# A two-network kernel on one Trainium2 core: the first block's steps in another order, and the last pair of output tiles behind the last weighted sums

## Chip, core and metric

The kernel runs on one core of a Trainium2 chip. The metric is the device time of one execution in microseconds (us). The engines are named as in the profile: PE (TensorE, matrix products; PEld its weight loads), DVE (VectorE), ACT (ScalarE), POOL (GpSimd, which here issues the indirect gathers), SP (SyncE, which issues the other DMAs).

## What is computed

Two networks in a row on 512 tokens of width 1024, in f32. The first puts 16 meta tokens in front; attention in four heads (two softmaxes each, the second subtracted) and a gated recurrence in four heads run side by side on one normed input, and their concatenation goes through `w_out`. Its feed-forward part chooses 16 of 16384 experts for each of 8 heads and token, from two lists of 128 key scores, and gathers a row of `u` and a row of `v` for each. The second network is a stick-breaking attention and a spatial gating, with gates and one output product.

```python
a = rmsnorm(h, mix_norm_w)                        # h: 16 meta tokens, then x
aq, ak, av, rq, rf, ri, rg = split(a @ w_in)
att = diff_attention(aq, ak, av, ...)             # p[0] - lam * p[1], causal
rec = hgrn2(rq, rf, ri, rg, lb, rec_norm_w)       # state per chunk of 64 tokens
h = (h + concat([att, rec]) @ w_out)[16:]
q = rmsnorm(h, ffn_norm_w) @ peer_w_query         # 8 heads x 2 x 128
experts, gates = top16(top16(q0 @ k0) + top16(q1 @ k1))
hid = gelu(u[experts] . xb) * gates
x = rmsnorm(h + hid . v[experts], final_norm_w)
x = x + (sigmoid(g_a) * (y_a @ w_up_a) + sigmoid(g_b) * (y_b @ w_up_b)) @ w_out_2
return rmsnorm(x, final_norm_g_2)
```

## The kernel before

The tokens are four blocks of 128. Block 3 is cut in two halves of 64 tokens for the second network, numbers 4 and 5 (`HALVES`). One Python list, `PLAN`, holds every step of the program as a tuple such as `("us", 0, 2)`; the programs of PE, ACT, DVE and SP each walk that list in order and issue their share of each step, so a row of the list sets the order on all of them, and nothing is reordered on the chip. The list is made of the steps of `opening_rows` (block 0's first network up to `w_out`), `opening_keys` (its key scores and the choice of experts), 256 ticks in which the gathers, dots, gelu and weighted sums of the experts run beside the other blocks' steps, `late_rows` (the second network of block 2 and half 4, spread over the last ticks) and `last_rows` (half 5). The gathers, 512 of 128 rows and 8 KB a row, can begin when the first head's choice is done.

Names of steps in the opening: `ak`, `aq`, `rf`, `rq` are four tiles each of the input product, done by columns; `ri`, `av`, `rg` four each by rows; `rotk`, `rotq` the rotation of keys and queries; `us` a head's two score products, `ue` its maxima (DVE) and exps (ACT), `uw` its weights (DVE), `ut` their transposition, `uv` the weighted sum of values; `fs`, `f`, `fq`, `f2` the forget gates; `lx`, `ly`, `lm` the preparation and the masked product of one of four levels of the recurrence; `kd`, `ke`, `kdt` the decayed keys and their transposition; `st` the products with the state; `r1` to `r3` and `a1` to `a3` the norms and the transposition of the two halves of the mixed rows; `out` the tiles of `w_out` (two column halves, four parts: 0 and 1 are fed by the attention, 2 and 3 by the recurrence); `xt` the transposition of the result for the query product `wq`, and `sc`, `tk` the key scores and the choice.

A weight tile is 512 KB. SP loads the tiles in the order in which the list uses them into four slots (`wbuf`), and waits for PE to be done with a slot before it fills it again. Results lie in eight PSUM banks: three `pa`, taken in turn and emptied by ACT; three `pb`, taken in turn and emptied by DVE; two `py`, which hold the experts' weighted sums and, in the opening, the sums of `out`.

In the opening as it is (lines 217 to 225) the recurrence's tiles `rf`, `rq` come first, then `ak`, `aq` with the levels between, then the pairs of `ri` and `av`. Only then begin the heads: a head's scores take two `pa` banks, and the causal mask is added to them by two products with `tri` on PE; the transposed weights take a third `pa` bank that ACT copies. The heads' steps alternate with the end of the recurrence and with the first `out` tiles, parts 2 and 3 ahead of 0 and 1.

The 16 meta rows of `ri` and `av` are products of their own in one shared bank (lines 1244 to 1246): for each pair of tiles two products a tile, all four accumulated into two groups of partitions, one for each of the two tiles.

```python
rows_ = [mm(meta[32 * m:32 * m + NM, :], src[:, 2 * i + k, P:], first_tile[m][:, k, :],
            i + k == 0, i == 3 and k == 1) for m in range(2)]
```

At the end `late_rows` (line 343) puts the eight tiles of `wo`, the second network's output product of block 2 and half 4, as four pairs behind the dots of ticks 252 to 255; the last pair stands ahead of the weighted sums of the last tick. `last_rows` then begins with `hu`: DVE copies the half's sums from `py` and multiplies them (`half_rows_up`), ACT works out their scale, PE transposes, DVE writes the columns; then PE does `q2r`, the first input tiles of the last half.

## Time and profile before

| what | us |
|---|---|
| median of 3 runs (lowest, highest) | 1907.61 (1905.46, 1907.68) |
| the profiled execution | 1902.93 |
| its span, first to last instruction | 1901.1 |
| PE busy in the span | 1493.0 (79%) |
| DVE, ACT, POOL busy | 1343.7, 681.4, 594.2 |
| from PE's first weight product to the copy of the first key scores | 13.1 to 135.8 |
| from the first gather to the last half's start | 147.6 to 1812 |

The mean granted clock of PE is 0.87 of full speed. The core's 16 DMA engines move 729.82 MB, 384 GB/s over the span; the gathers' queue holds 69.2% of their time and SP's queue 26.1%. In the chain of work that ended last PE has 35%, DMA 30%, DVE 22%. Lines such as L1170 are lines of the kernel; L1170 is the one place where every product is issued and L1643 the one for ACT's operations, so there the names tell the steps apart: `out<-in` by the program's buffers, with partitions x elements. `area`, `uv_rows`, `small`, `an` are SBUF buffers that hold many things in turn; before the gathers start, `uv_rows` (their ring) holds the opening's values.

### The profile page before, as it was taken

How to read it: one execution, taken by the hardware profiler on the slowest of the kernel's cores; microseconds unless marked ns; L12 is line 12 of the kernel's file. 1: busy time of each engine (PE TensorE's matmuls, PEld its weight loads, DVE VectorE, ACT ScalarE, POOL GpSimd, SP SyncE). 2: the span in 40 equal slices, each digit the busy share in tenths (PEclk: the TensorE clock that was granted, in tenths of full speed). 3: DMA queues.
4: the chain of work that ended last, by engine and by line, in shares of the span. 5: the costliest groups of instructions: out<-in, count | busy, mean ns of one | idle time of the engine just before them, and what ended most of it. 6: DMA issues, size and time to landing. Idle time of an engine off the chain costs nothing.

```text
span 1901.1 us, 27886 instructions
## 1 busy us (share of the span) xinstructions
PE 1493.0 (79%) x10478; PEld 791.1 (42%) x10478; DVE 1343.7 (71%) x3627; ACT 681.4 (36%) x1296; POOL 594.2 (31%) x530
## 2 busy tenths in 40 slices
PE   7986787657787876777379988878786767999987
PEld 7555453225454543235045433323232533444354
DVE  4347787966789889875777678996778576744433
ACT  3223433324344266231332123532133246642144
POOL 1003332433232344433434333343233342323100
PEclk9988997579898988789589989569997957999999
DMA  7649999999998999999999999999999999999997
GB/s 226 209 128 400 416 417 418 421 418 417 413 412 354 386 417 393 380 420 415 421 396 411 418 417 417 349 378 418 418 418 411 397 420 382 417 383 393 396 345 288
DMA packets 129384, 729.82 MB, mean 384 GB/s; under 512 B 14817, under 2 KB 16513, under 8 KB 63713
## 3 DMA queue, kind: packets, MB, share of 16 engines
q0 software_dynamic: 74304, 537.80, 69.2%
q1 hardware_dynamic: 54944, 190.23, 26.1%
q8 instruction: 83, 1.36, 0.3%
q14 instruction: 53, 0.43, 0.1%
HBM read 725.88 MB, written 2.10 MB: 383 GB/s over the span
## 4 chain that ended last, share of the span: by engine, by line
PE 35%; DMA 30%; DVE 22%; ACT 6%; issue 5%; POOL 2%; SPq 0%; DVEq 0%; POOLq 0%; ACTq 0%
DMA uv_rows<-in_peer_uv,small 25%; PE pa L1170 19%; PE pb L1170 8%; DVE uv_rows L2378 7%; PE py L1170 7%; DMA wbuf<-in_wt 4%; ACT area L1643 2%; ACT L1637 2%; POOL uv_rows L2676 2%; DMA xrep<-in_wt 1%; DVE tk L2388 1%; DVE tk L2389 1%; DVE area L2530 1%; DVE small L2365 1%; ACT small L1643 1%
## 5 line engine op out<-in xcount | busy, mean ns | idle before, releaser
L2676 POOL DMA_INDIRECT uv_rows<-in_peer_uv,small x512 | 586.1, 1145 | 1188.8 <-PE py L1170 966.6
L2378 DVE CUSTOM_DVE_ANT_0 uv_rows<-uv_rows,xrep 128x1024 f32<-128x1024 f32 x512 | 614.6, 1222 | 181.6 <-DMA uv_rows<-in_peer_uv,small 178.3
L1170 PE MATMUL py<-uv_rows,tk 64*32 64x512 f32 (+1 forms) x5120 | 342.3, 618 | 285.0 <-DVE tk L2389 284.5
L1170 PE MATMUL pa<-wbuf,area 128*128 128x512 f32 (+3 forms) x1152 | 367.8, 521 | 17.4 <-DMA wbuf<-in_wt 10.6
L1643 ACT ACTIVATE small<-small 128x2 f32<-128x2 f32 (+5 forms) x338 | 73.0, 217 | 825.2 <-DVE small L2378 787.4
L1637 ACT ACT_TABLE_LOAD x254 | 325.9, 1283 | 5.4 <-DVE small L2558 1.0
L1170 PE MATMUL pa<-area,wbuf 128*128 128x256 f32 (+2 forms) x1280 | 239.4, 346 | 21.3 <-issue 10.8
L1170 PEld LDWEIGHTS py<-uv_rows,tk 64*32 64x32 f32 x5120 | 71.7, 115 | 433.7 <-DVE tk L2389 381.0
L1170 PEld LDWEIGHTS pa<-wbuf,area 128*128 128x128 f32 (+2 forms) x1152 | 151.0, 173 | 230.4 <-issue 201.1
L1170 PEld LDWEIGHTS pa<-area,wbuf 128*128 128x128 f32 x1280 | 204.9, 201 | 78.4 <-issue 42.0
L1643 ACT ACTIVATE area<-pa 128x512 f32<-128x512 f32 (+8 forms) x240 | 88.2, 394 | 222.9 <-PE pa L1170 210.7
L1170 PE MATMUL pb<-wbuf,area 128*128 128x512 f32 (+1 forms) x376 | 146.7, 568 | 13.0 <-issue 5.3
L2388 DVE TENSOR_TENSOR tk<-small 128x2 f32<-128x2 f32 x256 | 41.5, 162 | 138.8 <-ACT small L1643 97.5
L1170 PE MATMUL pb<-area 128*128 128x128 f32 (+14 forms) x522 | 100.6, 369 | 1.9 <-ACT area L1643 1.1
L1170 PEld LDWEIGHTS pb<-wbuf,area 128*128 128x128 f32 (+1 forms) x376 | 58.2, 183 | 100.2 <-issue 87.1
L1643 ACT ACTIVATE area<-area 128x512 f32<-128x512 f32 (+4 forms) x103 | 65.8, 645 | 35.6 <-DVE area L2170 25.2
L1170 PEld LDWEIGHTS pa<-xnT,wbuf 128*128 128x128 f32 x512 | 66.1, 210 | 25.7 <-issue 19.3
L1170 PE MATMUL pa<-xnT,wbuf 128*128 128x128 f32 x512 | 70.7, 298 | 4.4 <-DMA wbuf<-in_wt 2.2
L1170 PEld LDWEIGHTS pb<-area 128*128 128x128 f32 (+4 forms) x522 | 63.1, 196 | 24.8 <-issue 19.3
L1170 PEld LDWEIGHTS pa<-area 128*128 128x128 f32 (+4 forms) x400 | 54.0, 213 | 32.3 <-issue 23.6
L1170 PE MATMUL pa<-area 128*128 128x128 f32 (+5 forms) x400 | 64.1, 316 | 1.8 <-DVE area L2209 0.8
L2389 DVE TENSOR_TENSOR tk<-small,tk 128x64 f32<-128x64 f32 x256 | 57.6, 225 | 8.9
(289 smaller groups left out, 1259.6 us busy)
## 6 DMA issues: line engine op xcount, KB each, us to landing
wbuf<-in_wt SPq DMA_DIRECT2D x301, 512.0 KB, 8.4
uv_rows<-in_wt SPq DMA_DIRECT2D x35, 512.0 KB, 8.2
uv_rows<-in_peer_uv,small POOLq DMA_INDIRECT x512, 13.6
wbuf<-in_skT SPq DMA_DIRECT2D x11, 256.0 KB, 7.9
h<-in_x SPq DMA_DIRECT2D x4, 512.0 KB, 7.0
out<-h SPq DMA_DIRECT2D x3, 512.0 KB, 7.8
area<-in_finw SPq DMA_DIRECT2D x2, 512.0 KB, 10.1
h<-in_wt SPq DMA_DIRECT2D x2, 512.0 KB, 14.3
```

Source lines behind the costliest of these rows:

```text
L1170: return nc.tensor.matmul(o, l, r, start=start, stop=stop, skip_group_check=True)
L1637: nc.scalar.preload_act_table_set(TABLES[func])
L1643: return nc.scalar.activation(dst, src, func, **more)
L2365: V.tensor_scalar(gate[to, cols], gexps[tok, g % 2, s_::TG], gsum[tok, g % 2, 1:2], None, ALU.mult)
L2378: last = V.tensor_tensor_reduce(uv_rows[:, n % RING, 0:D], uv_rows[:, n % RING, 0:D], xrep[:, b % 2, tokens_of(n), :], 1.0, 0.0, ALU.mult, ...
L2388: step(V.tensor_tensor(wcol[:, k % 2, :], dots[:, at:at + BATCH], gates, ALU.mult))
L2389: V.tensor_tensor(mix_w[k % 2], token_mask.unsqueeze(1).broadcast_to([P, BATCH, Q]), wcol[:, k % 2, :].unsqueeze(2).broadcast_to([P, BATCH ...
L2530: step(V.tensor_tensor_scan(rcs[:, 0:wide][:, ::-1], seg2[:, 0:wide], soft[:, 0:wide][:, ::-1], 0.0, ALU.mult, ALU.add))
L2676: nc.gpsimd.indirect_dma_start(uv_rows[:, n % RING, :], None, t["peer_uv"], bass.IndirectOffsetOnAxis(ap=expert_ids[:, c:c + 1].bitcast(U3 ...
```

## The change

It does four things. The opening's steps stand in a new order: keys and queries first, then `rf`, then the heads' scores, weights and transpositions between the `rq` tiles, the levels and the pairs of `ri` and `av`; then `rg`, all four weighted sums, the last level, and `out` with the attention's parts first. The scores of block 0 lie in the two `py` banks, one pair for all heads, and DVE adds the causal mask; the transposed weights go to `pb` banks and are copied by DVE. The meta rows' products of a pair of tiles get four groups of partitions instead of two, and the halves are added afterwards, by ACT's copies and two additions on DVE. The transposition `xt` of block 0 is cut in two, `xh`, the first ahead of the last `out` tile. At the end the last pair of `wo` tiles goes from `late_rows` into `last_rows`, behind the last weighted sums: the step `hu` is cut into `hv` (what DVE and ACT do with the rows) and `hu` (the transpositions and DVE's columns), and the pair stands between.

```diff
-    rows = [[("n0", b)], [("norm1", b)], rf, [("fs", g)], rq[0:2], [("lam",)], rq[2:4], [("f", b)], [("fq", g)]]
-    rows += [ak[0:1], [("f2", b), ("lx", b, 0)], ak[1:3], [("ly", b, 0)], ak[3:4], [("lx", b, 1), ("lm", b, 0), ("rotk", g)]]
-    rows += [aq[0:1], [("ly", b, 1)], aq[1:3], [("lx", b, 2), ("lm", b, 1)], aq[3:4], both(0), [("ly", b, 2), ("rotq", g)]]
-    rows += [both(1), [("lx", b, 3), ("lm", b, 2)], both(2), [("ly", b, 3), ("kd", b)], both(3), [("lm", b, 3), ("ke", b)]]
-    rows += [us(0), rg, [("uw", b, 0)], [("ut", b, 0)], us(1), [("kdt", b), ("uv", b, 0), ("uw", b, 1), ("st", b)]]
-    rows += [[("ut", b, 1)], us(2), [("r1", b), ("uv", b, 1), ("uw", b, 2), ("r2", b)], [("ut", b, 2)], us(3)]
-    rows += [[("r3", b), ("uv", b, 2), ("uw", b, 3)], out(0, 2, 3), [("ut", b, 3)], [("uv", b, 3)], out(1, 2, 3)]
-    return rows + [[("a1", b), ("a2", b), ("a3", b)], out(0, 0, 1), out(1, 0, 1)]
+    rows = [[("n0", b)], [("norm1", b)], [("lam",)], ak, aq[0:1], [("rotk", g)], aq[1:4], rf[0:1], [("rotq", g)], rf[1:4], [("fs", g)]]
+    rows += [us(0), [("f", b)], rq[0:2], [("uw", b, 0)], us(1), [("f2", b)], rq[2:4], [("ut", b, 0), ("fq", g)]]
+    rows += [[("uw", b, 1)], [("lx", b, 0)], us(2), both(0), [("ut", b, 1), ("ly", b, 0)], [("uw", b, 2)], [("lx", b, 1)]]
+    rows += [us(3), [("lm", b, 0), ("ut", b, 2)], both(1), [("ly", b, 1)], [("uw", b, 3)], [("lx", b, 2), ("lm", b, 1), ("ut", b, 3)]]
+    rows += [both(2), [("ly", b, 2)], [("lx", b, 3), ("lm", b, 2)], both(3), [("ly", b, 3), ("kd", b)]]
+    rows += [rg, [("uv", b, hh) for hh in range(HA)], [("a1", b)], [("lm", b, 3), ("ke", b)], [("a2", b)], [("kdt", b), ("a3", b)], [("st", b), ("r1", b)]]
+    rows += [out(0, 0, 1), out(1, 0, 1), [("r2", b), ("r3", b)], out(0, 2, 3), out(1, 2), [("xh", b, 0)], out(1, 3)]
+    return rows
...
-    steps = [("xt", 0), ("xn", 0), ("x2", 0)] + first + choose(0, 0, 1, 2, 3) + second + choose(0, 4, 5) + [("x3", 0)]
+    steps = [("xh", 0, 1), ("xn", 0), ("x2", 0)] + first + choose(0, 0, 1, 2, 3) + second + choose(0, 4, 5) + [("x3", 0)]
...
-    put(FIRST_HALF, ("ldhalf",), ("hu", h))
+    put(FIRST_HALF, ("ldhalf",), ("hv", h), ("hu", h))
...
-    for i, pair in enumerate(pairs_of(tiles("wo", g, 0) + tiles("wo", g, 1))):
+    for i, pair in enumerate(pairs_of(tiles("wo", g, 0) + tiles("wo", g, 1))[:-1]):
...
-    rows = [[("hu", b)], tiles("q2r", g), tiles("k2r", g), [("qt", b)], tiles("v2", g), [("kt", b)]]
+    rows = [[("hv", b)], tiles("wo", POST[1], 1)[2:], [("hu", b)], tiles("q2r", g), tiles("k2r", g), [("qt", b)], tiles("v2", g), [("kt", b)]]
...
-                return [psum_a[n % RA] for n in range(A_AT[s] - use(s)[0], A_AT[s])]
+                return psum_y
...
-                if s == ("rf", (0,), 3):
+                if s == ("ak", (0,), 3):
...
-                        rows_ = [mm(meta[32 * m:32 * m + NM, :], src[:, 2 * i + k, P:], first_tile[m][:, k, :],
-                                    i + k == 0, i == 3 and k == 1) for m in range(2)]
-                    rows_[0].then_inc(w_done, 1)
-                    rows_[1].then_inc(*((a_full, 1) if i == 3 else (w_done, 1)))
+                        for m in range(2):
+                            at = 32 * (2 * k + m)
+                            last = mm(meta[at:at + NM, :], src[:, 2 * i + k, P:], first_tile[m][:, k, :], i == 0, i == 3)
+                            if k:
+                                last.then_inc(*((a_full, 1) if m and i == 3 else (w_done, 1)))
...
-                    last = mm(psum_y[c][:, :], inputs_of((0,))[:, 2 * i + k, 0:P], w[:, k, :], i == 2 and k == 0, i == 1 and k == 1)
+                    last = mm(psum_y[c][:, :], inputs_of((0,))[:, 2 * i + k, 0:P], w[:, k, :], i + k == 0, i == 3 and k == 1)
...
-                bank, full = (b_bank, b_full) if b else (a_bank, a_full)
-                parts = [bank(), bank()]
+                if b == 0:
+                    if hh:
+                        pe.wait_ge(first_exps, hh)
+                    for part in range(2):
+                        rows_ = slice(DH * part, DH * (part + 1))
+                        last = mm(psum_y[part][:, 0:end], q[rows_, hh, 0:P], kT[rows_, hh, 0:end], True, True)
+                    last.then_inc(first_scores, 1)
...
+                if b == 0:
+                    ps = b_bank()
+                    nc.tensor.transpose(ps[0:NM, 0:P], ww[:, 0:NM], ident)
+                    nc.tensor.transpose(ps[:, P:2 * P], ww[:, NM:NM + P], ident).then_inc(b_full, 1)
+                    return
                 ps = a_bank()
...
+                fn(v[0:NM, 4, :], ps[32:32 + NM, :], ACT.Copy)
+                fn(meta_parts[0:NM, 0, :], ps[64:64 + NM, :], ACT.Copy)
+                empty(meta_parts[0:NM, 1, :], ps[96:96 + NM, :])
...
+                    dve.wait_ge(first_scores, hh + 1)
                     banks = score_banks(b, hh)
+                    for part in range(2):
+                        last = V.tensor_tensor(banks[part][:, NM:nk], banks[part][:, NM:nk], tri, ALU.add)
+                    step(last)
                 for part in range(2):
...
+            def half_columns(b):
+
+                m = half_index(b)
                 ps = cut(bank()[:, :], 4, P)
...
+                elif name == "ut" and s[1] == 0:
+                    ps = bank()
+                    V.tensor_copy(wT0[0:NM, s[2], 0:P], ps[0:NM, 0:P])
+                    emptied(V.tensor_copy(wT0[:, s[2], P:2 * P], ps[:, P:2 * P]))
+                elif name == "xh":
+                    c = s[2]
+                    emptied(V.tensor_tensor(xnT[:, 4 * c:4 * c + 4, :], cut(bank()[:, :], 4, P),
+                                            ffnwT[:, 4 * c:4 * c + 4].unsqueeze(2).broadcast_to([P, 4, P]), ALU.mult))
+                elif name == "av" and s[1:] == ((0,), 3):
+                    dve.wait_ge(a_free, A_AT[s])
+                    V.tensor_tensor(rec_v_meta, rec_v_meta, meta_parts[0:NM, 0, :], ALU.add)
+                    V.tensor_tensor(v[0:NM, 4, :], v[0:NM, 4, :], meta_parts[0:NM, 1, :], ALU.add).then_inc(meta_values, 1)
...
+                elif name == "hv":
+                    half_rows_up(s[1])
                 elif name == "hu":
-                    half_rows_up(s[1])
+                    half_columns(s[1])
```

The changed kernel's instructions, first on PE where the heads stand. Before, around the second head's scores (`pa<-area 128x144`), behind `rg`: the first head's weights transposed (L1362, L1368), then scores and mask, then `kdt` (L1299, L1301) and the first weighted sum.

```order
L1362 MATMUL pa<-ident,uv_rows 16x128 [waits a_free,wt_ready]
L1368 MATMUL pa<-ident,uv_rows 128x128
L1170 MATMUL pa<-area 128x144 [waits a_free,b_free]
L1170 MATMUL pa<-area 128x144
L1170 MATMUL pa<-tri,ident 128x128 x2
L1299 MATMUL pa<-ident,area 16x128 [waits a_free,kd_ready]
L1299 MATMUL pa<-ident,area 16x128 x3
L1301 MATMUL pa<-ident,area 128x128 [waits a_free]
L1301 MATMUL pa<-ident,area 128x128 x3
L1170 MATMUL pa<-area,uv_rows 128x128 [waits a_free]
```

After, around the third head's scores, which now lie in `py` between tiles:

```order
L1377 MATMUL pb<-ident,uv_rows 16x128 [waits b_free,wt_ready]
L1378 MATMUL pb<-ident,uv_rows 128x128
L1175 MATMUL py<-area 128x144 [waits first_exps,b_free]
L1175 MATMUL py<-area 128x144
L1175 MATMUL pa<-wbuf,area 128x512 [waits a_free,w_full0]
L1175 MATMUL pa<-wbuf,area 128x512
L1175 MATMUL pa<-wbuf,area 128x512 [waits w_full1]
L1175 MATMUL pa<-wbuf,area 128x512
L1175 MATMUL pa<-wbuf,area 16x512 x4
L1377 MATMUL pb<-ident,uv_rows 16x128 [waits b_free,wt_ready]
L1378 MATMUL pb<-ident,uv_rows 128x128
```

The mask's two products are gone from PE, the scores wait for the exps of the head before (`first_exps`) and the transposed weights have left `pa`; the four products of meta rows stand in one row as before.

Second, PE at the end of the recurrence. Before, the recurrence's mixed rows are transposed (L1332) while two heads are still to be finished, with `out` between:

```order
L1332 MATMUL pb<-ident,area 128x128 [waits b_free,mixrows]
L1332 MATMUL pb<-ident,area 128x128 x3
L1170 MATMUL pa<-area,uv_rows 128x128 [waits a_free]
L1170 MATMUL pa<-area,uv_rows 128x128
L1170 MATMUL py<-wbuf,area 128x512 [waits w_full0,b_free]
L1170 MATMUL py<-wbuf,area 128x512
L1170 MATMUL py<-wbuf,area 128x512 [waits w_full1]
L1170 MATMUL py<-wbuf,area 128x512
L1362 MATMUL pa<-ident,uv_rows 16x128 [waits a_free,wt_ready]
L1368 MATMUL pa<-ident,uv_rows 128x128
```

After, behind the last weighted sum: the last level's products, `kdt`, the attention's mixed rows (L1339) and the state's products, with no tile between.

```order
L1175 MATMUL pb<-area 128x128 [waits b_free,x_ready]
L1175 MATMUL pb<-area 128x128 x3
L1175 MATMUL pb<-area 128x128 [waits b_free]
L1175 MATMUL pb<-area 128x128 x3
L1305 MATMUL pa<-ident,area 16x128 [waits a_free,kd_ready]
L1305 MATMUL pa<-ident,area 16x128 x3
L1307 MATMUL pa<-ident,area 128x128 [waits a_free]
L1307 MATMUL pa<-ident,area 128x128 x3
L1339 MATMUL pb<-ident,uv_rows 128x128 [waits b_free,mixrows]
L1339 MATMUL pb<-ident,uv_rows 128x128 x3
L1175 MATMUL pb<-area 128x128 [waits meta_values,b_free,a_free]
L1175 MATMUL pb<-area 128x128 x3
```

The heads' last steps and the `out` tiles no longer alternate; `out` now begins behind the state's products.

Third, PE at the end, from the last pair of `wo` tiles (`pb<-wbuf`) to the first product of the last half (`pa<-wbuf`). Before:

```order
L1170 MATMUL pb<-wbuf,area 128x512 [waits w_full3]
L1170 MATMUL pb<-wbuf,area 128x512
L1170 MATMUL pb<-wbuf,area 64x256 x4
L1170 MATMUL pb<-wbuf,area 128x512 [waits w_full0]
L1170 MATMUL pb<-wbuf,area 128x512
L1170 MATMUL pb<-wbuf,area 64x256 x4
L1170 MATMUL py<-uv_rows,tk 32x256 [waits mix_ready]
L1170 MATMUL py<-uv_rows,tk 32x256 x15
L1219 MATMUL pb<-ident,an 128x128 [waits b_free,u_ready]
L1219 MATMUL pb<-ident,an 128x128 x3
L1170 MATMUL pa<-wbuf,area 64x256 [waits a_free,w_full1,b_free]
```

After:

```order
L1175 MATMUL py<-uv_rows,tk 32x256 [waits mix_ready]
L1175 MATMUL py<-uv_rows,tk 32x256 x15
L1175 MATMUL pb<-wbuf,area 128x512 [waits w_full3]
L1175 MATMUL pb<-wbuf,area 128x512
L1175 MATMUL pb<-wbuf,area 64x256 x4
L1175 MATMUL pb<-wbuf,area 128x512 [waits w_full0]
L1175 MATMUL pb<-wbuf,area 128x512
L1175 MATMUL pb<-wbuf,area 64x256 x4
L1224 MATMUL pb<-ident,an 128x128 [waits b_free,u_ready]
L1224 MATMUL pb<-ident,an 128x128 x3
L1175 MATMUL pa<-wbuf,area 64x256 [waits a_free,w_full1,b_free]
```

The weighted sums (`py<-uv_rows,tk`) have moved ahead of the pair. On SP the load of the last norm's weights now stands ahead of the pair's two tiles.

## Rows read from the trace of the kernel before

**Rows 1.** The stretches of the span; busy us of each engine (count), PE's granted clock, DMA share, GB/s.

```profile
13.10:86.20 73.10, 71.75 (x415) 51.25 (x416) 31.99 (x89) 21.88 (x52) 0.00 (x0) 1.00 0.68 222
86.20:135.80 49.60, 41.63 (x180) 27.20 (x179) 17.74 (x36) 12.63 (x40) 0.00 (x0) 0.83 0.35 112
...
147.30:1784.30 1637.00, 1268.27 (x8943) 644.57 (x8942) 1234.31 (x3349) 592.37 (x1090) 582.01 (x509) 0.86 1.00 405
...
1812.00:1816.80 4.80, 0.66 (x5) 0.43 (x6) 3.83 (x9) 2.94 (x8) 0.00 (x0) 0.92 0.97 346
```

**Rows 2.** The chain of waits in order of time: start us, us, what.

```profile
135.36 0.48 ACT sc L1643
...
147.57 10.38 DMA uv_rows<-in_peer_uv,small
```

**Rows 3.** Three stretches of the opening, columns as in rows 1.

```profile
92.30:99.10 6.80, 6.18 (x28) 5.77 (x30) 1.16 (x2) 0.82 (x3) 0.00 (x0) 0.50 0.00 0
102.50:112.80 10.30, 9.73 (x25) 5.48 (x26) 3.96 (x11) 2.14 (x10) 0.00 (x0) 0.50 0.03 5
126.40:129.80 3.40, 2.09 (x11) 1.02 (x9) 1.58 (x3) 1.58 (x4) 0.00 (x0) 1.00 0.72 227
```

**Rows 4.** PE's instructions by line and form, 13 to 90 us; xcount, busy us, mean ns.

```profile
L1170 PE MATMUL pa<-wbuf,area 128*16 128x512 f32 x32 | 7.6, 595 | 0.0
```

**Rows 5.** PE's timeline: start us, us, xcount, [idle before <-releaser].

```profile
78.73 0.71 PE L1170 MATMUL pa<-tri,ident 128*128 128x128 f32 x4
79.28 7.03 PE L1170 MATMUL pa<-wbuf,area 128*128 128x512 f32 x16
...
103.07 0.38 PE L1362 MATMUL pa<-ident,uv_rows 128*16 128x128 f32 x1 [2.15 <-ACT uv_rows L1643]
...
120.26 7.13 PE L1170 MATMUL py<-wbuf,area 128*128 128x512 f32 x16 [0.85 <-DVE area L2240]
```

**Rows 6.** PE's timeline in the middle, products of the experts' weighted sums.

```profile
259.60 1.09 PE L1170 MATMUL py<-uv_rows,tk 64*32 64x512 f32 x16 [0.65 <-DVE tk L2389]
```

**Rows 7.** DVE's timeline in the opening, before and at the first head's maxima.

```profile
77.57 0.73 DVE L2187 COPY_PREDICATED area<-area,pb 128x512 f32<-128x512 int32 x1 [9.54 <-PE pb L1170]
...
79.97 0.68 DVE L2205 TENSOR_TENSOR area<-area 128x512 f32<-128x512 f32 x1
80.57 0.51 DVE L2282 TENSOR_REDUCE small<-pa 128x1 f32<-128x144 f32 x2
```

**Rows 8.** ACT's timeline in the opening, the first head's exps.

```profile
81.32 0.38 ACT L1643 ACTIVATE uv_rows<-pa,small 128x144 f32<-128x144 f32 x1 [3.69 <-DVE small L2288]
...
82.17 1.28 ACT L1637 ACT_TABLE_LOAD   x1
```

**Rows 9.** The chain again, DVE's forget gates and a level's first step.

```profile
29.92 0.89 DVE area L2137 x4
...
33.08 0.20 DVE area L2150
...
35.11 0.42 DVE area L2169
...
36.21 0.34 DVE area L2170
```

**Rows 10.** PE's timeline at the end.

```profile
1804.96 5.93 PE L1170 MATMUL pb<-wbuf,area 128*128 128x512 f32 x24
1810.82 1.09 PE L1170 MATMUL py<-uv_rows,tk 64*32 64x256 f32 x32
1815.29 0.66 PE L1219 MATMUL pb<-ident,an 128*128 128x128 f32 x4 [3.37 <-DVE an L2427]
1816.79 6.65 PE L1170 MATMUL pa<-wbuf,area 128*64 128x256 f32 x32 [0.85 <-DVE area L2430]
```

**Rows 11.** DVE's timeline at the end.

```profile
1805.06 0.22 DVE L2389 TENSOR_TENSOR tk<-small,tk 128x64 f32<-128x64 f32 x1
...
1811.01 0.42 DVE L2642 TENSOR_TENSOR h<-h,pb 128x256 f32<-128x256 f32 x1 [0.41 <-PE pb L1170]
```

More of the change, by code:

```diff
@@ L710, in build @@
         ratio = cut(small.take(2), 2, 1)
+        rr0 = cut(small.take(2 * HA), HA, 2)
         el = small.take(HR)
@@ L1308, in state_step @@
                 if b == 0:
+                    pe.wait_ge(meta_values, 1)
                     ps = b_bank()
@@ L1352, in scores @@
                 for ps in parts:
-                    mm(ps[:, end - lo - P:end - lo], ident, tri, False, True).then_inc(full, 1)
+                    mm(ps[:, end - lo - P:end - lo], ident, tri, False, True).then_inc(b_full, 1)
                 if lo:
-                    mm(bank()[:, 0:2 * NM], q[:, hh, P * j:P * (j + 1)], k_meta[:, hh, :, :], True, True).then_inc(full, 1)
+                    mm(b_bank()[:, 0:2 * NM], q[:, hh, P * j:P * (j + 1)], k_meta[:, hh, :, :], True, True).then_inc(b_full, 1)
             def turned_weights(b, hh):
@@ L1781, in attention_exps @@
                 es = attention_buffers(b)[0]
-                banks = score_banks(b, hh) if b else [bank(), bank()]
+                banks = score_banks(b, hh)
                 for part in range(2):
-                    fn(es[:, part, lo:nk], banks[part][:, 0:nk - lo], ACT.Exp, scale=DH ** -0.5, bias=nm[:, q, part:part + 1],
-                       accum_out=rsum[:, q, part:part + 1]).then_inc(b_free if b else a_free, 1)
+                    last = fn(es[:, part, lo:nk], banks[part][:, 0:nk - lo], ACT.Exp, scale=DH ** -0.5, bias=nm[:, q, part:part + 1],
+                              accum_out=rsum[:, q, part:part + 1])
+                    if b:
+                        last.then_inc(b_free, 1)
+                    elif part:
+                        last.then_inc(first_exps, 1)
                 if lo:
@@ L1961, in _ @@
                     attention_exps(*s[1:])
-                elif name == "ut":
+                elif name == "ut" and s[1]:
                     take_turned(*s[1:])
```

49 lines of the change are left out of this document (33 added, 16 removed).

## Prediction

> **What bounds the kernel now.** I read the busy time by stage first, then the chain of waits, then the single engines in the two stages that the change touches. The stages show three regimes [rows 1]. From 147.3 to 1784.3 us the DMA share is 1.00: the gathers of expert rows hold the middle, 86% of the span, and PE, busy 1268 of 1637 us, is not its limit. Before that lies the opening, block 0's first network: from 13.1 to 86.2 us PE is busy 71.75 of 73.10 us at the full clock (2.4 GHz), and from 86.2 to 135.8 us only 41.63 of 49.60 us, at a mean granted clock of 0.83. After it lies the last half block, which begins with a hole: from 1812.0 to 1816.8 us PE is busy 0.66 of 4.80 us.
>
> The chain says why the opening counts [rows 2]: ACT's copy of the first key scores ends at 135.84 us, DVE's choice of experts follows at once, and the first gathered row is under way at 147.57 us. Nothing gathers before. So the opening is serial with the middle, and what is taken from it comes off the end one to one: the middle waits for bytes, not for a time of day, and the change leaves its steps, its 512 gathers and the order of its loads as they are.
>
> Inside the opening there are three losses: PE's idle time, 1.35 + 7.97 = 9.3 us [rows 1]; the half clock (1.2 GHz) from 92.3 to 99.1 and from 102.5 to 112.8 us with 6.18 and 9.73 us of PE busy [rows 3]; and work that PE need not do or could do side by side.
>
> **Part 1, products of the meta rows.** The four pairs of ri/av tiles have 32 records 16 rows tall, 7.6 us of PE in all, 1.9 us a pair [rows 4]. Eight records of a 128x512 product fill 3.5 us alone (half of 7.03 us for 16, [rows 5]), so two of the meta records run at a time. The change gives each of a pair's four products a column group of its own. Where the weighted sums of experts already lie in different groups, 16 records of 512 columns take 1.09 us in all, against 7.03 for 16 of full height [rows 5, 6]. Four at a time is half of 1.9 us, plus an end that shows: I take 0.87 us saved a pair, **-3.5 us** (bounds 0, if they don't overlap further, and -3.8, exactly half). The price is on other engines: ACT copies two more 16x512 pieces, DVE adds two; they come behind av's last tile, while PE does the 7.03 us of rg [rows 5], so they cost nothing; without rg behind them the first weighted sum would wait some 2 us.
>
> **Part 2, the causal mask.** PE loses two products with tri a head. From the start of one group to the start of the next the first head's cost 79.28 - 78.73 = 0.55 us [rows 5]; four are **-2.2 us** at the full clock (the half-clock share is in part 4; bounds -2.0 and -2.7). DVE's two 128x128 additions in their place lengthen the head's chain by an estimated 0.6 us: the 128x144 maximum takes 0.26 [rows 7]. They show only where the scores are waited for, in part 3.
>
> **Part 3, waits of PE.** The old waits, 9.3 us, are all up for change: the longest is 2.15 us behind ACT's copies of a head [rows 5]. In the new order I find these. (a) The four heads' chains: maxima 0.6 with the mask 1.2 us, exps 0.85 us [rows 7, 8], possibly a table load of 1.28 [rows 8]. Between two heads' scores PE has two rq tiles or a pair of ri and av, an estimated 3.5 us or more (as two of rg's four tiles, [rows 5]), which covers a chain by itself; but DVE also has the forget gates, 3.1 us, and their second part, 2.0 us, in the same queue (29.92 to 33.05 and 33.08 to 35.09 us, [rows 9]). I allow four short waits, 2.5 us together. (b) The third weighted sum waits for a bank that ACT empties behind the exps of kd, a table load of 1.28 and the gate: 1.3 us. (c) Behind the four weighted sums PE has only the last level's eight products, and then waits for DVE's two masked copies and the three operations of ke, from 77.57 to 80.65 us in the trace, **3.1 us** [rows 7]. (d) st, out's third pair, the second half's transposition and the query tile wait about 0.8 us each, as an old pair of out did (0.85, [rows 5]): 3.2; the scores 0.4. Together 10.5 us against 9.3, **+1.2 us** (bounds -3 and +6; the low end if (a) and (b) are covered, the high end if every head waits as long as the worst old one, 2.15).
>
> The transposition in halves hides the first half behind out's last tile: counted in (d). The scores' two banks (py) are free, since out begins after the last head. The 36 loads of these steps change only order; four slots hold either order, and the angle tables move four tiles forward, with their consumer.
>
> **Part 4, the clock.** 15.9 us of PE busy at half speed [rows 3] are 8.0 us lost. There the work was a few products, a copy, a wait, again and again, for 20 us. In the new order that pattern is gone from the heads, whose gaps are filled with tiles; it is left in one place, from wait (c) through the transpositions of kd to the state's update. I take the loss of one old stretch, the shorter, whose work is the same: 6.18 us at half speed, 3.1 us. So **-4.9 us** (bounds 0 and -8).
>
> Sum of the opening: -3.5 - 2.2 + 1.2 - 4.9 = **-9.4 us**, of 122.7 us between 13.1 and 135.8.
>
> That transpositions let the clock fall is seen both ways here: from 126.4 to 129.8 us PE has eight transpositions and two waits, busy 2.09 of 3.40 us, and is granted 1.00 throughout [rows 3]. The Trainium skill, *TensorE: Matmul & The Clock Gate*, Part 4, says that a transposition does not count as PE being busy in the clock's eyes. By that rule the new stretch of a wait and twelve transpositions stays at the low level as long as before; the trace agrees with it for 92.3 to 99.1 us and not for 126.4 to 129.8, so it is a rival, not the sum.
>
> **Part 5, the end.** Now PE does the last pair of wo tiles, 1804.96 to 1810.82 us, then the last weighted sums, 1.09 us, then idles 3.37 us while DVE copies and scales the half block's rows, then four transpositions, then 0.85 us for DVE's columns; the products of q2r start at 1816.79 us [rows 10]. The weights of those last sums were ready at 1805.28 us [rows 11]. With the pair moved behind, the sums run from 1805.3 to 1806.4; DVE's 3.37 us end at 1809.8, while PE does the pair, 5.9 us, until 1812.3. Transpositions and columns take 1.5 us as before (1815.29 to 1816.79). DVE's additions of the pair now stand in front of the columns: the last, which ended 0.5 us behind the pair (0.42 us from 1811.01, [rows 11]), fits into the transpositions' time. q2r starts at 1813.8: **-3.0 us** (bounds 0, and -4.1, all the idle time of that window [rows 1]). On SP's queue the load of the norm's weights now stands ahead of the pair's two tiles. If it has to wait for its ring slot, the tiles wait too, and then PE does.
>
> **Sum:** -9.4 - 3.0 = -12.4 us. The profiled execution took 1902.93 us, 0.25% under the median of the three runs, 1907.61. So 1890.5 on its basis and **1895.2 us** on the median's. Some 0.2%, 3.8 us, is what a measurement of this kernel can tell from no change.
>
> **Rivals.**
> R1: the clock stays low at the end of the opening as long as before. For it: the small products, copies and waits that filled the old low stretches now follow one another without a tile between. Against: the row at 126.4 us. Part 4 falls away: -7.5, 1900.1 us.
> R2: no low stretch at all, the rest as I have it: the 3.1 us come off too, -15.5, 1892.1 us. Against: the wait (c) is longer than any of the old.
> R3, the slower end: the scores have one pair of banks, so each head's scores wait for the exps of the one before (pa's three banks let a head start ahead). If what DVE and ACT have in their queues between the heads all comes to stand in PE's way, it is the gates, 5.1, three steps of a level, 1.4 each (35.11 to 36.55, [rows 9]), three table loads, 3.8, and three pairs of exps, 2.6 [rows 8]: 15.7 us in place of 2.5, and a low stretch more, 3.1. That is +16.3, total +3.9 us, 1911.5 us. It decides from 15.6 us of waits between us0 and us3 (2.5 + 12.4 + 3.8 - 3.1). Against: PE has some 3.5 us of tiles between any two heads, and at most 3.4 us of DVE's work (2.0 and 1.4) stands between the same two.
> R4: the four meta products still run two at a time: -8.9, 1898.7 us. For it: nothing in the trace shows four 16-row groups with 128 rows of depth. Against: the weighted sums [rows 6].
> R5: the moved pair's tiles are late behind the norm's load, the tail gives nothing: -9.4, 1898.2 us. Against: PE began the old last pair with no wait [rows 10], so its tiles were there early.
> R6: waits of 8 to 15 us in the opening eat most of the gain: within 0.2%.
>
> **Chances.** Forecast 0.47, R1 0.18, R2 0.09, R4 0.07, R5 0.06, R6 0.08, R3 0.05. Faster: the first five, 0.87; same 0.08; slower 0.05. The range reaches from all the gains at their bounds (opening -15, tail -4: 1888.5) to R1 with the long waits of part 3 (about -4: 1903.5); it leaves R3 and R6 out, and a little on the fast side.
>
> **What would show it.** In the changed profile: the meta products about 1 us a pair; no tri product before the gathers; PE's waits from 13 us to the scores' copy near 10.5 us, the longest of them before kd's transpositions, 3 us; one half-clock stretch of 6 to 7 us; the first scores copied at about 126.4 us; the last weighted sums right behind 1805 less the shift, and q2r 7.5 to 8 us behind the last wo pair's start. Wrong it would be if the waits between the heads' scores pass 6 us, if the clock is at 0.5 for over 10 us, or if the middle does not carry the shift, which the time from the first gather to the last weights would show: 1805.28 - 147.57 = 1657.7 us now.

## The result and the profile after

The changed kernel took 1895.99 us, median of 4 runs (1889.95 to 1897.94), against 1907.24 us, median of 4, for the kernel before on the same chip: a ratio of 0.9937, 95% interval 0.9917 to 0.9957. That is 11.2 us between the medians and 12 us by the ratio; 12.4 us was forecast. Its profiled execution took 1896.04 us with a span of 1894.2 us. The two profiles alone differ by 6.9 us, since the one of before was 4 us under its median; the table cuts both spans at the places that the prediction speaks of, and shows where the 6.9 us come from:

| stretch | before | after | difference |
|---|---|---|---|
| to the first weight product | 13.09 | 12.70 | -0.4 |
| to the copy of the first key scores | 122.7 | 113.9 | -8.9 |
| to the first gather | 11.7 | 11.8 | 0.0 |
| to the last expert weights | 1657.7 | 1661.8 | +4.1 |
| to the last half's first product | 11.5 | 8.5 | -3.0 |
| to the end | 84.3 | 85.5 | +1.2 |

The first lines of the changed kernel answer to [rows 1]: the busy time by stretch, cut where its own stages end.

```profile
12.70:83.80 71.10, 68.95 (x415) 49.95 (x415) 37.87 (x120) 24.75 (x66) 0.00 (x0) 1.00 0.70 229
83.80:126.20 42.40, 35.36 (x161) 24.68 (x161) 16.21 (x23) 9.14 (x21) 0.00 (x0) 0.88 0.40 127
...
138.30:1779.50 1641.20, 1269.66 (x8947) 642.98 (x8948) 1234.87 (x3350) 591.97 (x1091) 587.99 (x510) 0.86 1.00 404
...
1800.20:1808.70 8.50, 7.54 (x60) 3.24 (x60) 4.94 (x11) 3.78 (x9) 0.00 (x0) 1.00 0.51 176
```

PE's idle time in the opening is 2.15 + 7.04 = 9.2 us, as before. The middle's DMA share is 1.00 again. The stretch from the last expert weights to the last half has 7.54 us of PE in 8.50, where [rows 1] had a hole of 4.80 us with 0.66.

The chain of waits, as in [rows 2]:

```profile
126.10 0.48 ACT sc L1672
...
138.34 11.34 DMA uv_rows<-in_peer_uv,small
```

The scores are copied at 126.58 us (126.4 was forecast), and 11.8 us later the first gathered row is under way.

PE's timeline in the opening; the columns are those of [rows 5]:

```profile
44.84 0.52 PE L1175 MATMUL py<-area 64*128 64x144 f32 x4 [0.55 <-ACT uv_rows L1672]
...
49.72 4.68 PE L1175 MATMUL pa<-wbuf,area 128*128 128x512 f32 x16
...
56.75 2.05 PE L1175 MATMUL pb<-area 128*128 128x128 f32 x16 [1.58 <-DVE area L2216]
...
58.86 4.58 PE L1175 MATMUL pa<-wbuf,area 128*128 128x512 f32 x16
...
91.94 0.61 PE L1305 MATMUL pa<-ident,area 128*16 128x128 f32 x4 [2.97 <-DVE area L2240]
...
96.92 3.78 PE L1175 MATMUL pa<-area 128*128 128x128 f32 x16 [0.85 <-DVE area L2244]
...
110.85 5.42 PE L1175 MATMUL py<-wbuf,area 128*128 128x512 f32 x12 [0.85 <-DVE area L2275]
...
119.65 0.66 PE L1224 MATMUL pb<-ident,h 128*128 128x128 f32 x4 [1.22 <-DVE h L2662]
121.09 3.84 PE L1175 MATMUL pa<-xnT,wbuf 128*128 128x128 f32 x32 [0.78 <-DVE xnT L2651]
125.29 0.71 PE L1175 MATMUL pa<-wbuf,qp 128*128 128x128 f32 x4 [0.37 <-ACT qp L1672]
```

A pair of ri and av takes 4.6 to 4.7 us where it took 5.4. The waits between the heads are 0.55 and 1.58 us; the longest is the 2.97 us in front of kd's transpositions; 0.85 stands before the state's second product and out's third pair, 1.22 and 0.78 before and behind the second half's transposition, 0.37 before the scores.

Two stretches of the changed kernel at the low clock, as in [rows 3]:

```profile
92.60:102.90 10.30, 9.45 (x41) 8.46 (x40) 1.78 (x3) 1.77 (x3) 0.00 (x0) 0.50 0.00 0
1864.00:1867.50 3.50, 3.43 (x16) 1.93 (x17) 0.46 (x3) 1.12 (x5) 0.00 (x0) 0.52 1.03 408
```

The first begins at kd's transpositions and lasts 10.3 us with 9.45 us of PE busy, half speed. The second is new, in the last half.

PE's timeline at the end, as in [rows 10]:

```profile
1800.24 1.10 PE L1175 MATMUL py<-uv_rows,tk 64*32 64x256 f32 x32 [2.16 <-DVE tk L2430]
1801.27 5.93 PE L1175 MATMUL pb<-wbuf,area 128*128 128x512 f32 x24
1807.13 0.66 PE L1224 MATMUL pb<-ident,an 128*128 128x128 f32 x4
1808.70 3.67 PE L1175 MATMUL pa<-wbuf,area 128*64 128x256 f32 x32 [0.92 <-DVE area L2475]
...
1813.88 1.08 PE L1175 MATMUL pa<-uv_rows,area 128*64 128x256 f32 x8 [0.64 <-DMA uv_rows<-in_wt]
1815.36 2.26 PE L1175 MATMUL pa<-uv_rows,area 128*64 128x256 f32 x16 [0.39 <-DMA uv_rows<-in_wt]
...
1864.07 3.63 PE L1175 MATMUL pb<-uv_rows 128*64 128x256 f32 x16 [2.74 <-ACT uv_rows L1672]
```

The last weighted sums (`py<-uv_rows,tk`) now wait 2.16 us for the expert weights and start the moment these are there; the pair of wo tiles runs while DVE and ACT do the rows, so the transpositions at 1807.13 have no wait before them. The first product of the last half is no longer at the low clock: 3.67 us for 32 records, 6.65 before. Behind it PE waits for weight tiles (0.64 and 0.39 us), and at 1864.07 sixteen records take 3.63 us at the low clock.

### The profile page after: what moved, and what is told of

It reads as the page before. It is cut to its first block, busy times and chain, and to the rows that moved or that the text cites. A ratio compares the mean times of both kernels' runs of the same rounds, so it can differ in the third digit from the quotient of the medians.

```text
span 1894.2 us, 27867 instructions
## 1 busy us (share of the span) xinstructions
PE 1483.8 (78%) x10462; PEld 784.5 (41%) x10462; DVE 1347.6 (71%) x3645; ACT 680.6 (36%) x1290; POOL 597.8 (32%) x530
## 4 chain that ended last, share of the span: by engine, by line
PE 33%; DMA 30%; DVE 23%; ACT 6%; issue 5%; POOL 2%; SPq 0%; POOLq 0%; DVEq 0%; ACTq 0%
DMA uv_rows<-in_peer_uv,small 23%; PE pa L1175 18%; PE pb L1175 8%; DVE uv_rows L2419 8%; PE py L1175 6%; DMA wbuf<-in_wt 5%; ACT L1666 3%; ACT area L1672 2%; POOL uv_rows L2735 2%; DMA xrep<-in_wt 1%; DMA uv_rows<-in_wt 1%; DVE tk L2429 1%; DVE tk L2430 1%; DVE area L2575 1%; DVE small L2406 1%
## 5 line engine op out<-in xcount | busy, mean ns | idle before, releaser
L1175 PE MATMUL pa<-wbuf,area 128*128 128x512 f32 (+3 forms) x1152 | 363.3, 516 | 16.3 <-DMA wbuf<-in_wt 8.6
L1175 PEld LDWEIGHTS pa<-area 128*128 128x128 f32 (+3 forms) x384 | 52.5, 212 | 29.9 <-issue 20.7
L1175 PE MATMUL pa<-area 128*128 128x128 f32 (+4 forms) x384 | 61.5, 312 | 1.4 <-DVE area L2244 0.8
```

The lines of the kernel that those rows point to most:

```text
L1175: return nc.tensor.matmul(o, l, r, start=start, stop=stop, skip_group_check=True)
```

## The experiments

Each kernel was timed against the kernel before in one job on the same chip; "us" is the median. The ratio is that of the timed runs. There were three jobs on three chips: a "before" of 1904.62 stands for chip 1, 1904.29 for chip 13 and 1904.52 for chip 0. What is said below in us of a whole kernel is worked out from the ratio.

| kernel | us | before | ratio, interval | to the scores' copy | middle |
|---|---|---|---|---|---|
| changed, again | 1892.92 | 1904.62 | 0.9940 (0.9919 to 0.9961) | 113.6 | 1659.8 |
| changed, third time | 1896.09 | 1904.52 | 0.9951 (0.9939 to 0.9963) | 113.8 | 1665.0 |
| new opening alone | 1898.95 | 1904.62 | 0.9970 (0.9957 to 0.9983) | 113.4 | 1666.0 |
| the same again | 1897.08 | 1904.52 | 0.9957 (0.9945 to 0.9970) | 113.7 | 1661.4 |
| new end alone | 1904.78 | 1904.62 | 0.9996 (0.9983 to 1.0010) | 122.2 | 1664.0 |
| the same again | 1902.24 | 1904.52 | 0.9987 (0.9977 to 0.9996) | 122.5 | 1662.8 |
| level ahead of the sums | 1894.62 | 1904.62 | 0.9941 (0.9920 to 0.9963) | 112.3 | 1661.8 |
| state ahead of the norm | 1897.60 | 1904.29 | 0.9958 (0.9943 to 0.9973) | 117.4 | 1662.5 |
| wo pair split | 1895.09 | 1904.29 | 0.9942 (0.9924 to 0.9959) | 112.1 | 1666.8 |
| meta rows in two groups | 1894.48, one run | 1904.29 | | 113.0 | 1661.7 |
| mask on PE | 1889.25, one run | 1904.29 | | 111.3 | 1660.2 |
| before, again | 1901.97, one run | 1904.52 | | 122.2 | 1658.8 |

"To the scores' copy" runs from the first weight product, "middle" from POOL's issue of the first gather to the last expert weights, both in the profile of that kernel (kernel before in its first profile: 122.7 and 1659.0; changed: 113.9 and 1663.1).

### The middle, and the two halves of the change

The kernel changed, a second and a third time, and the kernel before a second time, with no edit:

> The changed kernel once more, unchanged, to get its ratio with a narrower interval and a second profile of its middle. In the first pair of profiles the first gather came 9.2 us earlier but the last expert weights only 5.1 us earlier, so 4.1 us went in the middle. Theory A (the middle takes over any shift one to one, and differs by some us from execution to execution): the opening and the end repeat within 0.3 us, the stretch from first gather to last expert weights differs from the first profile's 1661.8 us by some us in either direction, and the ratio is near 0.9937 (total about -12 us). Theory B (an earlier start makes the middle longer): the stretch is again near 1662 us, against 1657.7 in the kernel before, and the total is near -8 us.

> The changed kernel a third time, for its total beside the two halves of the change on the same chip. Theory A (the halves add up): its gain is the sum of the two runs above within 2 us. Theory B (they help each other): again -11 to -12 us and 4 us or more above that sum.

> The kernel before, unchanged, for a second profile of its middle. In its first profile the stretch from the first gather's issue to the last expert weights took 1659.0 us, the shortest of all profiles so far, and the execution was 4 us under the median. Theory A (the middle varies and the first profile was a short one): 1661 us or more. Theory B (the old opening has a shorter middle): 1659 us or less.

The opening repeats within 0.3 us, the stretch from weights to the last half within 0.02 us (8.52, 8.51, 8.51). The middle does not: 1663.1, 1659.8 and 1665.0 us for one and the same kernel. So the 4.1 us of the first pair of profiles need not be a loss that belongs to the change. The kernel before gave 1658.8, again a short one, which is the value of theory B. But the kernel with the old opening and the new end had 1664.0 and 1662.8.

The new opening alone is the changed kernel with these lines put back:

```diff
-    for i, pair in enumerate(pairs_of(tiles("wo", g, 0) + tiles("wo", g, 1))[:-1]):
+    for i, pair in enumerate(pairs_of(tiles("wo", g, 0) + tiles("wo", g, 1))):
...
-    rows = [[("hv", b)], tiles("wo", POST[1], 1)[2:], [("hu", b)], ...]
+    rows = [[("hv", b)], [("hu", b)], ...]
```

> The changed kernel with its end put back: the last pair of wo tiles again ahead of the last weighted sums. My theory: the opening's shift of 9 us is kept and the 3.0 us of the end are lost, so about -9 us against the kernel before, and the last half's first products start about 11.5 us behind the last expert weights instead of 8.5. Rival (the end gives nothing, as the low clock only moves to another place in the last half): as the changed kernel within 1 us, some -11 to -12 us.

> The new opening alone, a second time. Its first scores came 9.3 us sooner than in the kernel before, but the total was only 5.7 us shorter (95% interval 3.2 to 8.2 us), and its profile had 1666.0 us from the first gather's issue to the last expert weights, against 1659.0 to 1664.0 in the four others. Theory A (the middle differs by some us from execution to execution, and the opening's gain is carried in full): now -7 to -10 us, and another length of the middle. Theory B (the new opening alone loses some 3 us in the middle): again -5 to -6 us and some 1666 us.

The new end alone is the kernel before with the two lines above in their other form, and with `hu` cut into `hv` and `hu` on ACT and DVE as in the change.

> The kernel before with the new end alone: the last pair of wo tiles behind the last weighted sums, the step of the half block cut in two. My theory: -3 us (the first products of the last half about 8.5 us behind the last expert weights instead of 11.5). Rival (what the start of the last half gains is given back behind it, by weight tiles that come no sooner or by another low stretch of the clock): -1 to 0 us, with the stretch from the last half's first product to the end longer by 2 to 3 us.

> The new end alone, a second time. Its total was 0.2 us shorter (interval from 3.2 shorter to 1.9 longer). Theory A (it gains 3 us between the last expert weights and the last half's first product, and gives 1.1 us back behind it): -1 to -3 us. Theory B (alone it gains nothing, since PE's chain of wo pairs then ends when the weights come): within 1 us of the kernel before.

The opening alone gave 5.7 us, then 8.2; the end alone 0.8 (0.04% of 1904.6; its second expectation says 0.2), then 2.5. In the last job the halves make 10.7 us and the whole 9.3, which is theory A's; in the first job they made 6.5 us and the whole 11.4, which is nearer to theory B. So the runs do not show closer than some 3 us that the halves add up. Of a gain of some 9 us at the scores' copy, 5.7 and 8.2 us arrived; with the middle differing by some 5 us between profiles of one kernel that is no contradiction, but nor do the runs show that the last 1 to 3 us of the gain arrive.

What the end does is plain in PE's timeline. With the new opening alone, the pair, then the sums, then 3.38 us of waiting:

```profile
1803.04 5.93 PE L1175 MATMUL pb<-wbuf,area 128*128 128x512 f32 x24
1808.90 1.09 PE L1175 MATMUL py<-uv_rows,tk 64*32 64x256 f32 x32
1813.37 1.11 PE L1224 MATMUL pb<-ident,an 128*128 128x128 f32 x4 [3.38 <-DVE an L2468]
```

With the new end alone, the last two sums (64 records), then the pair, then the transpositions without a wait:

```profile
1808.94 1.96 PE L1170 MATMUL py<-uv_rows,tk 64*32 64x256 f32 x64
1810.83 5.93 PE L1170 MATMUL pb<-wbuf,area 128*128 128x512 f32 x24
...
1818.27 3.67 PE L1170 MATMUL pa<-wbuf,area 128*64 128x256 f32 x32 [0.92 <-DVE area L2434]
```

The last half's first product comes 11.5, 11.0, 12.9 and 10.9 us behind the expert weights in the four profiles with the old end (the kernel before and the new opening alone, two each), and 8.5 to 8.6 us in the five of the changed kernel and the new end alone. From there to the end it was 84.3 and 84.6 us in the two profiles of the kernel before, 84.8 and 84.7 with the new opening alone, and 85.3 to 85.5 with the new end in four of these five profiles (83.8 in the fifth, where the sixteen records of 1864.07 run at the full clock): mostly some 0.9 us are given back, so that the end is worth about 2 us.

### Parts 1 and 2 of the prediction, undone

The meta rows' products back in two groups:

```diff
-                        for m in range(2):
-                            at = 32 * (2 * k + m)
-                            last = mm(meta[at:at + NM, :], ..., i == 0, i == 3)
+                        rows_ = [mm(meta[32 * m:32 * m + NM, :], ...,
+                                    i + k == 0, i == 3 and k == 1) for m in range(2)]
```

> The changed kernel with the meta rows' products back in two groups, without ACT's two extra copies and DVE's two additions. My theory: the four pairs of tiles take 5.4 us each again instead of 4.6, and the first scores come 3.4 us later (117.1 us behind the first weight product instead of 113.7). Rival (the two extra copies and additions held up the last level and the sums behind it): the pairs are longer, but some 1 us comes back at the waits behind rg, in all +2.4.

PE's timeline, the first two pairs:

```profile
48.91 5.53 PE L1175 MATMUL pa<-wbuf,area 128*128 128x512 f32 x16
...
58.89 5.43 PE L1175 MATMUL pa<-wbuf,area 128*128 128x512 f32 x16
```

The pairs take 5.43 again, 0.85 us more each. From the first head's scores to the first weighted sum it is 47.05 us against 43.7 to 43.8 in the three profiles of the changed kernel: +3.3, and my theory for this stretch. That the scores' copy still came no later than in the changed kernel (113.0) has other reasons: from there to out's first tile it takes 15.9 us and not 18.4, which is the clock (below), and 0.9 us less ahead of the first scores and 0.7 us less behind out's first tile, whose cause is open.

The mask back on PE:

```diff
+                        mm(psum_y[part][:, 0:end], ..., True, False)
+                    for part in range(2):
+                        last = mm(psum_y[part][:, end - P:end], ident, tri, False, True)
...
-                    for part in range(2):
-                        last = V.tensor_tensor(banks[part][:, NM:nk], banks[part][:, NM:nk], tri, ALU.add)
-                    step(last)
```

> The changed kernel with the causal mask back on PE, two products a head in the scores' banks, and no addition on DVE. My theory: 0.55 us a head more on PE, less what the heads' waits (0.55 and 1.58 us in the changed kernel) lose with a DVE chain that is 0.5 us shorter: the first scores 1.2 to 2.2 us later than in the changed kernel. Rival (DVE is the engine in short supply between the heads, so each addition is paid in full): no later, within 0.5 us.

PE's timeline at the second head's scores and at the first masked level:

```profile
45.25 0.52 PE L1175 MATMUL py<-area 64*128 64x144 f32 x4
...
58.05 2.05 PE L1175 MATMUL pb<-area 128*128 128x128 f32 x16 [0.94 <-DVE area L2218]
```

The wait of 0.55 us at the second head is gone and that of 1.58 us is 0.94. From the first scores to the first weighted sum it takes 44.5 us, 0.8 more than the changed kernel. So of the 2.2 us that PE is spared, DVE's additions take back 1.4, and 1.2 us of that stands in these two waits; this lies between my theory and the rival. That the scores' copy came 2.5 us sooner than in the changed kernel (111.3) is again the clock behind the weighted sums: 15.9 us and not 18.4.

### The low clock

The last level ahead of the sums:

```diff
-    rows += [rg, [("uv", b, hh) for hh in range(HA)], [("a1", b)], [("lm", b, 3), ("ke", b)], [("a2", b)], ...
+    rows += [rg, [("lm", b, 3), ("ke", b)], [("uv", b, hh) for hh in range(HA)], [("a1", b)], [("a2", b)], ...
```

> The changed kernel with the last level's products and the operations of ke put ahead of the four weighted sums, directly behind rg, so that DVE works on them while PE does the sums. It takes away the wait of 3.0 us in front of kd's transpositions; the transpositions themselves stay together, twelve in a row, with a wait of about 1.7 us in front of the attention's four. Theory A (the low clock at the end of the opening came from that wait): the low stretch of 10.3 us goes too, the first scores are copied 5 to 6 us earlier than in the changed kernel, and the total is about -17 us against the kernel before. Theory B (the transpositions bring the low clock, whatever stands in front): the low stretch stays at 7 to 10 us and the first scores come 1 to 2 us earlier, total about -13 us.

```profile
86.47 3.40 PE L1175 MATMUL pa<-area,uv_rows 16*128 16x128 f32 x16
89.70 0.60 PE L1305 MATMUL pa<-ident,area 128*16 128x128 f32 x4
...
93.16 0.66 PE L1339 MATMUL pb<-ident,uv_rows 128*128 128x128 f32 x4 [2.42 <-DVE uv_rows L2263]
```

```profile
90.90:94.30 3.40, 1.14 (x9) 0.97 (x10) 1.85 (x4) 2.22 (x5) 0.00 (x0) 1.00 0.00 0
94.30:101.10 6.80, 5.95 (x29) 5.65 (x28) 1.00 (x2) 0.60 (x1) 0.00 (x0) 0.50 0.01 2
```

The wait before kd's transpositions is gone, but 2.42 us stand in front of the attention's, and the low stretch begins behind that and lasts 6.8 us. The number, 1.4 us sooner, is theory B's; but the wait had moved and not gone, so this run does not decide. The next one was to take it away, with `[("kdt", b)], [("a1", b)], [("st", b)], [("a2", b), ("a3", b)], [("r1", b)]` behind the sums:

> The last level ahead of the weighted sums as in the run before, and now kd's transpositions and the whole state update ahead of the norm of the attention's rows, so that their norm is ready before PE comes to transpose them. In the run before, the wait of 2.97 us had only moved: 2.42 us stood in front of the attention's transpositions, and the low clock began behind it and lasted 6.8 instead of 10.3 us. Now no wait over 1 us is left between rg and the output tiles; the transpositions and the small products of the state are the same. Theory A (the long wait brings the low clock): no low stretch, from the first weight product to the scores' copy some 109 us instead of 112.3. Theory B (transpositions and small products bring it by themselves): a low stretch of 7 us or more stays, some 111 us.

```profile
85.90:89.30 3.40, 3.40 (x19) 2.51 (x19) 2.15 (x4) 1.11 (x4) 0.00 (x0) 1.00 0.49 167
89.30:99.60 10.30, 8.83 (x40) 7.95 (x37) 2.07 (x3) 4.02 (x7) 0.00 (x0) 0.50 0.00 0
103.00:106.40 3.40, 2.86 (x4) 1.31 (x5) 2.69 (x5) 0.51 (x2) 0.00 (x0) 0.50 0.00 0
```

```profile
102.03 0.66 PE L1339 MATMUL pb<-ident,uv_rows 128*128 128x128 f32 x4 [2.29 <-DVE uv_rows L2263]
```

Of the clock theory B was right: there is a low stretch of 10.3 us, and no long wait stands before it. From 85.9 to 89.3 us PE is busy 3.40 of 3.40 us, with the four heads' weighted sums and, from 89.09 us, the first of kd's transpositions, and then the clock falls. The total was neither's. And the norm of the attention's rows came late again: its last operation stood in DVE's queue behind two that wait for the state's last product, so that 2.29 us of waiting and a second low stretch follow (and a third one of 3.4 us in the query products, from 123.5 us). So a long wait is not needed for the fall. Whether the small products or the transpositions bring it, these runs do not tell apart: the fall comes where kd's transpositions begin.

The split pair was meant for the end:

```diff
-    for i, pair in enumerate(pairs_of(tiles("wo", g, 0) + tiles("wo", g, 1))[:-1]):
-        put(t + 27 + i, *pair)
+    for i, pair in enumerate(pairs_of(tiles("wo", g, 0) + tiles("wo", g, 1))):
+        put(t + 27 + i, *pair[:1 if i == 3 else 2])
```

> The changed kernel with only one of the two moved tiles of wo behind the last weighted sums, the other ahead of them again. In the changed kernel PE waits 1.9 to 2.2 us for the last expert weights, and has nothing else to do there. Theory A: a tile (3.0 us) fills that wait, the sums start 1 us later, but the rest of the pair is 3 us shorter: the last half's first product comes 7.0 us behind the last expert weights instead of 8.5, and the total is 1 to 1.5 us shorter than the changed kernel's. Rival: the last half waits for its weight tiles instead (0.3 to 0.6 us waits already stand there), its stretch to the end grows by what is gained, and the total stays.

```profile
1806.35 1.09 PE L1175 MATMUL py<-uv_rows,tk 64*32 64x256 f32 x32
...
1810.77 0.65 PE L1224 MATMUL pb<-ident,an 128*128 128x128 f32 x4 [0.39 <-DVE an L2468]
1812.73 3.67 PE L1175 MATMUL pa<-wbuf,area 128*64 128x256 f32 x32 [1.31 <-DVE area L2475]
...
1819.86 1.08 PE L1175 MATMUL pa<-uv_rows,area 128*64 128x256 f32 x8 [0.84 <-DMA uv_rows<-in_wt]
```

In this execution PE's chain of wo pairs ended only at 1806.35 us, 3.8 us after the weights, so there was no wait to fill: the last half starts 10.2 us behind the weights and waits 0.84 us for a weight tile. The total is that of the changed kernel, so neither theory was tried. But its opening has the same instructions in the same order as the changed kernel's, and there it shows something else:

```profile
91.70:95.10 3.40, 3.32 (x15) 2.75 (x16) 1.11 (x3) 1.19 (x2) 0.00 (x0) 0.51 0.02 5
95.10:102.00 6.90, 6.05 (x37) 4.55 (x37) 2.98 (x6) 0.60 (x1) 0.00 (x0) 1.00 0.00 0
```

The third profile of the changed kernel, then the runs with the meta rows in two groups and with the mask on PE:

```profile
93.00:103.20 10.20, 9.35 (x41) 8.21 (x40) 1.94 (x3) 1.58 (x3) 0.00 (x0) 0.50 0.00 0
94.30:97.70 3.40, 3.31 (x15) 2.75 (x16) 1.11 (x3) 1.19 (x2) 0.00 (x0) 0.51 0.02 5
93.00:96.40 3.40, 3.33 (x15) 2.77 (x16) 1.11 (x3) 1.18 (x2) 0.00 (x0) 0.50 0.02 5
```

The same steps, the same 2.97 us of waiting before them, and the low stretch is 3.4 us here against 10.2 to 10.3 us in the three profiles of the changed kernel and in both of its opening alone. The runs with the meta rows in two groups and with the mask on PE also have 3.4 us. From the first weighted sum to out's first tile that is 15.9 us in these three and 18.3 to 18.4 in the changed kernel: 2.5 us. What decides the length stays open: the three short ones were all taken on chip 13 and four of the five long ones on chips 0 and 1 (the chip of the first profile is not on record), so it may be the chip or the execution as well as the kernel. Nor is the short one all gain. With the pair split a second low stretch of 3.4 us follows, in the query products, whose first 32 records take 5.47 us against 3.84 in the changed kernel:

```profile
118.11 5.47 PE L1175 MATMUL pa<-xnT,wbuf 128*128 128x128 f32 x32 [0.78 <-DVE xnT L2651]
```

## Why the prediction came out as it did

**Parts 1 and 2.** The meta products: 3.5 us forecast, 0.85 us a pair, 3.4 us measured, and 3.3 when undone. The mask: PE lost the 2.2 us, and the waits that this causes were in part 3; undone, both together are worth 0.8 us.

**Part 3.** 10.5 us of waits were forecast, 9.2 measured, so no change against before instead of +1.2. (c) was right in size and place, 2.97 for 3.1; the heads' waits are 2.1 for 2.5; (d) 4.1 for 3.6. (b), the third weighted sum behind ACT, 1.3 us, did not occur: the sixteen records of the four heads run without a gap. ACT's table load and gate (83.24 to 85.13 us) were over while PE was at the first two sums.

**Part 4 is the step that was mis-sized.** One low stretch was forecast, at the right place, 6 to 7 us long and 3.1 us dear. It was 10.3 us with 9.45 us of PE busy, 4.7 us dear: a gain of 3.3 us and not 4.9. A clock at 0.5 for over 10 us is one of the three things that the prediction itself named as showing it wrong. That the opening came out near the forecast is luck in part, as the 1.6 us too much here and the 1.3 us of (b) too little nearly cancel: -3.4 - 2.2 - 0.1 - 3.3 = -9.0 us, measured -8.9, forecast -9.4. R1, as long a low clock as before, would have had 15.9 us of busy time in it; the changed kernel lies between the two. The prediction also cited the Trainium skill, *TensorE: Matmul & The Clock Gate*, Part 4, by which a transposition does not count as PE being busy in the same way, and took from it, for rival R1, a low stretch as long as before. 3.4 and 10.3 us for one sequence show that the twelve transpositions alone do not fix the length. The place of the fall in the changed kernel, 0.7 us behind the start of kd's transpositions, agrees with it.

**Part 5.** The last half's first product behind the weights: 8.5 us, 3.0 less, as forecast, in the three profiles of the changed kernel (9.5 us in the run with the meta rows in two groups, where PE came later to the sums). The way differs in one point: the sums were forecast to wait 0.3 us for the weights and waited 2.16, but the 8.5 us count from the weights. What the prediction put at nothing is the time behind it, where the first pair of profiles gives back 1.2 us: the tiles of the last half now come just too late, and a low stretch stands further on in place of that at q2r. So the end gave 1.8 us there and not 3.0. The fear of R5, that the pair's tiles come late, did not come true: the pair starts without a wait.

**The carry.** The prediction's third sign of being wrong was a middle that does not carry the shift. From the first gather to the last weights the first profile has 1661.8 us for 1657.7, so that sign came as well; the repeats do not settle whether it belongs to the change. That the middle takes over a shift one to one is neither shown nor refuted closer than 2 us. The four profiles with the old opening have 1658.8 to 1664.0 us, mean 1661.2, the changed kernel and its opening alone 1659.8 to 1666.0, mean 1663.1. The total, 12, 11 and 9 us in three comparisons, lies around 9 + 3 - 1. The median within 1 us of the forecast, 1895.99 for 1895.2, is therefore closer than the steps were, and in part luck. R3 is out: the waits between the heads are 2.1 us, not 16.

## What to carry to other kernels

Where work stands in front of a stretch that is full of transfers, look for the time until the first transfer: some 9 us less there brought 6 to 8 us in the total here. PE's idle time, its clock and products that could lie side by side are three separate accounts. When a step moves to another engine, count it on the chain of waits that it joins: two additions a head on DVE cost 1.4 of the 2.2 us that PE was spared. A change of some us in a kernel bound by transfers is judged by the repeated stretches of its profile beside its totals, since totals of one kernel differ by as much (1889.95 to 1897.94 us in four runs).

## What the runs showed of the hardware

The instructions alone do not fix the length of a low-clock stretch: the same opening was granted 0.50 (1.2 GHz) for 10.2 to 10.3 us in five profiles of two kernels and for 3.4 us in one of a third, a difference of 2.5 us up to out's first tile. The Trainium skill, *TensorE: Matmul & The Clock Gate*, Part 1, says that the chip's look at PE's activity runs freely and does not begin anew with the kernel, so the same work can meet it differently. The runs do not speak against that, but none tries it by itself, and the five long stretches agree with one another. And the stretch that is bound by gathers, of the same 512 gathers each time, differs by up to 5 us between profiles of one kernel (1659.8 to 1665.0 us), at a DMA share of 1.00.
